# Ten projection units of the first mixer, each as seven block products

## The diff under test

The units `ab2` to `ab11` are each computed as 2 x 2 blocks (128 tokens or 512 inner rows by 256 columns) with seven block products in place of eight. VectorE forms four sums of token blocks once (`mix_tokens`), and for each unit four sums of weight blocks (`mix_weights`, `mix_last`). Four of the products accumulate one after the other in one PSUM bank, and ScalarE copies the bank out after each of them; VectorE adds the other partial results to the copies (`blend`). TensorE waits for those copies and sums before it goes on in a bank (`copied`, `combined`). The functions of a unit then read SBUF. The heads' products are placed inside units, as `fill` behind the second product and as `gap` behind the fifth; the first product of the next unit also stands in the gap.

```diff
...
+        token_mix = [by_chunk(yT[:, r:r + 2, :], P) for r in (8, 10, 14, 12)]
+        weight_mix = [[by_chunk(x[:, 4 * i:4 * i + 4, :], SEQ) for i in range(2)]
+                      for x in (rows_of(tok[:, 2, :, :]), feat[:, 0:8, :])]
+        conv_raw = rows_of(tok[:, 3, :, :])
...
+        def fast_job(name):
+            plan[name] = {b: uses[b] for b in range(4)}
+            fast[name] = len(fast)
+            for b in range(4):
+                fast_uses[b] = len(fast)
 
         flip = [0]
         mores = [More(layer) for layer in range(2)]
...
-        for n in (2, 3):
-            pair_job(f"ab{n}")
-        single_job("gate_cols")
-        pair_job("gate_rows")
-        job("fix", 5)
-        for n in (4, 5):
-            pair_job(f"ab{n}")
+        for n in range(2, 12):
+            fast_job(f"ab{n}")
+        job("gate_cols", 4)
+        job("gate_rows", 6, 7)
...
+        def fast_bank(name, part):
+            return bank[part or (0, 3)[fast[name] % 2]][:, 0:SEQ]
...
+        def place(name, t, c):
+            if name in tok_sets:
+                i, half = tok_sets[name]
+                return tok[:, i, t, half * 512 + c * SEQ:half * 512 + (c + 1) * SEQ]
+            m = {"ab6": 0, "ab7": 4}[name] + 2 * c
+            return conv_raw[:, m:m + 2, t * P:(t + 1) * P]
...
+            def product(name, part, x, y, first):
+                o = fast_bank(name, part)
+                for m in range(1 if name in tok_sets else 2):
+                    cols = slice(m * P, (m + 1) * P)
+                    for k in range(4):
+                        if name in tok_sets:
+                            last = nc.tensor.matmul(o, x[:, k, :], y[:, k, :], start=first and k == 0, stop=k == 3,
+                                                    skip_group_check=True)
+                        else:
+                            last = nc.tensor.matmul(o[:, cols], y[:, k, cols], x[:, k, :],
+                                                    start=first and m == 0 and k == 0, stop=k == 3,
+                                                    skip_group_check=True)
+                return last
...
+            def first_product(name, n):
+                b = (0, 3)[fast[name] % 2]
+                if plan[name][b]:
+                    pe.wait_ge(stored[b], plan[name][b])
+                if fast[name] > 1:
+                    pe.wait_ge(copied, 3 * (fast[name] - 1))
+                unit_in(n)
+                product(name, 0, token_block(0, 0), weight_block(n, 0, 0), True).then_inc(first_done, 1)
+            def other_products(name, n, fill=None, gap=None):
+                unit, sums = fast[name], mixes(name)
+                rest_in(n)
+                if plan[name][1]:
+                    pe.wait_ge(stored[1], plan[name][1])
+                if unit:
+                    pe.wait_ge(combined, 3 * unit - 2)
+                product(name, 1, token_block(0, 1), weight_block(n, 1, 0), True).then_inc(product_done, 1)
+                if fill:
+                    fill()
+                pe.wait_ge(weights_mixed, 4 * unit + 3)
+                pe.wait_ge(tokens_mixed, 3)
+                pe.wait_ge(first_copied, unit + 1)
+                product(name, 0, token_mix[1], sums[0], False).then_inc(product_done, 1)
+                if plan[name][2]:
+                    pe.wait_ge(stored[2], plan[name][2])
+                if unit:
+                    pe.wait_ge(combined, 3 * unit)
+                product(name, 2, token_mix[2], sums[1], True)
+                pe.wait_ge(copied, 3 * unit + 1)
+                product(name, 0, token_mix[0], weight_block(n, 0, 1), False).then_inc(product_done, 1)
+                if gap:
+                    gap()
+                pe.wait_ge(copied, 3 * unit + 2)
+                pe.wait_ge(tokens_mixed, 4)
+                product(name, 0, token_mix[3], weight_block(n, 1, 1), False).then_inc(product_done, 1)
+                pe.wait_ge(weights_mixed, 4 * unit + 4)
+                pe.wait_ge(combined, 3 * unit + 2)
+                product(name, 2, token_block(1, 1), weight_block(n, 1, 0), False).then_inc(product_done, 1)
...
+            first_product("ab2", unit_no(0, 2))
+            fold_groups("gates", "gate_sum", HEADS)
+            other_products("ab2", unit_no(0, 2), None, lambda: first_product("ab3", unit_no(0, 3)))
+            other_products("ab3", unit_no(0, 3), gate_turns, lambda: first_product("ab4", unit_no(0, 4)))
+            other_products("ab4", unit_no(0, 4), None, lambda: first_product("ab5", unit_no(0, 5)))
+            def first_ret_scores():
+                s_ret(0)
+                s_ret(1)
+            def first_ret_values():
+                router_fix()
+                y_ret(0)
+                y_ret(1)
+            def last_ret_scores():
+                first_product("ab7", unit_no(0, 7))
+                s_ret(2)
+                s_ret(3)
+            def last_ret_values():
+                y_ret(2)
+                y_ret(3)
+            def ret_turns():
+                y_turn(0, 0)
+                y_turn(0, 1)
+            def first_ml_scores():
+                first_product("ab11", unit_no(0, 11))
+                s_ml(0)
+                s_ml(1)
+            def first_ml_values():
+                y_ml(0)
+                y_ml(1)
+            def last_ml_scores():
+                s_ml(2)
+                s_ml(3)
+            other_products("ab5", unit_no(0, 5), first_ret_scores, lambda: first_product("ab6", unit_no(0, 6)))
+            other_products("ab6", unit_no(0, 6), first_ret_values, last_ret_scores)
+            other_products("ab7", unit_no(0, 7), last_ret_values, lambda: first_product("ab8", unit_no(0, 8)))
+            other_products("ab8", unit_no(0, 8), None, lambda: first_product("ab9", unit_no(0, 9)))
+            other_products("ab9", unit_no(0, 9), None, lambda: first_product("ab10", unit_no(0, 10)))
+            other_products("ab10", unit_no(0, 10), ret_turns, first_ml_scores)
+            other_products("ab11", unit_no(0, 11), first_ml_values, last_ml_scores)
...
+            def first_copy(name):
+                act.wait_ge(first_done, fast[name] + 1)
+                if name == "ab8":
+                    act.wait_ge(weights_mixed, 4 * fast["ab7"] + 4)
+                fn(place(name, 0, 0), held_part(name, 0), ACT.Copy).then_inc(first_copied, 1)
+            def sum_copy(name, *which):
+                for i in which:
+                    act.wait_ge(product_done, 5 * fast[name] + (2, 3, 4)[i])
+                    fn(place(name, *((1, 0), (1, 1), (0, 1))[i]), held_part(name, 0), ACT.Copy).then_inc(copied, 1)
...
+            def mix_tokens(*which):
+                half = lambda t, kh: hT[:, 4 * kh:4 * kh + 4, t * P:(t + 1) * P]
+                terms = ((half(1, 0), half(1, 1), ALU.add, 0), (token_mix[0], half(0, 0), ALU.subtract, 1),
+                         (half(0, 0), half(1, 0), ALU.subtract, 0), (half(0, 1), token_mix[1], ALU.subtract, 3))
+                for i in which:
+                    x, y, op, done = terms[i]
+                    dve.wait_ge(tokens_mixed, done) if done else None
+                    V.tensor_tensor(token_mix[i], x, y, op).then_inc(tokens_mixed, 1)
+            def unit_weights(name):
+                return ring[:, unit_no(0, int(name[2:])) % RING, :].rearrange("p (k n) -> p k n", k=KC)
+            def mix_weights(name):
+                unit, w, sums = fast[name], unit_weights(name), mixes(name)
+                n = unit_no(0, int(name[2:]))
+                dve.wait_ge(ring_full[n % RING], landed(n))
+                dve.wait_ge(ring_rest[n % RING], landed(n))
+                if unit:
+                    dve.wait_ge(product_done, 5 * unit - 2)
+                V.tensor_tensor(sums[1], w[:, 4:8, SEQ:], w[:, 0:4, SEQ:], ALU.subtract).then_inc(weights_mixed, 1)
+                V.tensor_tensor(w[:, 0:4, SEQ:], w[:, 0:4, SEQ:], w[:, 0:4, 0:SEQ], ALU.subtract) \
+                    .then_inc(weights_mixed, 1)
+                dve.wait_ge(weights_mixed, 4 * unit + 2)
+                V.tensor_tensor(sums[0], w[:, 4:8, SEQ:], w[:, 0:4, SEQ:], ALU.subtract).then_inc(weights_mixed, 1)
+            def mix_last(name):
+                unit, w, sums = fast[name], unit_weights(name), mixes(name)
+                dve.wait_ge(product_done, 5 * unit + 1)
+                dve.wait_ge(weights_mixed, 4 * unit + 3)
+                V.tensor_tensor(w[:, 4:8, 0:SEQ], w[:, 4:8, 0:SEQ], sums[0], ALU.subtract).then_inc(weights_mixed, 1)
+            def blend(name, *which):
+                unit = fast[name]
+                for i in which:
+                    dve.wait_ge(product_done, 5 * unit + (1, 3, 5)[i])
+                    if i == 0:
+                        dve.wait_ge(first_copied, unit + 1)
+                    else:
+                        dve.wait_ge(copied, 3 * unit + (2 if i == 1 else 1))
+                    o = place(name, *((0, 0), (1, 1), (1, 0))[i])
```

(245 more changed lines are left out.)

51 lines of the change are left out of this document (21 added, 30 removed).

## What the kernel has to compute

```python
def _mixer_ab(x, pos, w_in, ...):          # x: 256 x 1024
    proj = x @ w_in                        # 12 units of 512 columns, and 8 gate columns
    rq, rk, rv, rg, mq, mk, mv, mo, mi, mf = _split(proj, RET_SPLITS + ML_SPLITS)
    q = _rotary(_heads(rq, RET_H), pos)
    k = _rotary(_heads(rk, RET_H), pos) * RET_DK ** -0.5
    y_ret = _head_norm(_retention(q, k, _heads(rv, RET_H)), ...) * silu(rg)
    qk = silu(_causal_conv(concatenate([mq, mk]), ml_conv_w, ml_conv_b))
    ...
    h = _mlstm(q, k, v, i_pre, logf) * sigmoid(mo)
    y_ml = _head_norm(h, ML_H, ml_norm_g, True)
    return concatenate([y_ret, y_ml], axis=-1) @ w_out
```

## Baseline

| what | value |
|---|---|
| time, median of 3 runs (lowest to highest) | 990.93 us (989.57 to 992.8) |
| span of the profiled execution | 989.8 us |
| TensorE (PE) busy | 955.5 us, 97% |
| VectorE (DVE) busy | 299.3 us, 30% |
| ScalarE (ACT) busy | 224.1 us, 23% |
| chain that ended last | PE 83%, DMA 13%, DVE 2% |
| granted TensorE clock, mean | 0.997 |

### Profiler output for the unedited kernel

How to read it: one execution, slowest core, us unless ns; L and a number is a source line. 1 busy time by engine, 2 the same in 40 slices (tenths; PEclk the granted TensorE clock), 3 DMA queues, 4 the chain that set the end, 5 groups by cost and what they waited for, 6 DMA issues and landing times.

```text
span 989.8 us, 10007 instructions
## 1 busy us (share of the span) xinstructions
PE 955.5 (97%) x3984; PEld 512.0 (52%) x3984; DVE 299.3 (30%) x773; ACT 224.1 (23%) x466; POOL 15.4 (2%) x29
## 2 busy tenths in 40 slices
PE   8999999999999999989899999999998999999996
PEld 7644865554543355333384558887545333443322
DVE  4230261332421212120425334554325120131204
ACT  1020343220212012110302433432522111111101
POOL 2000000000000000000000000000000000000001
PEclk9999999999999999999999999999999999999998
DMA  8983424162889999999994424344646899999993
GB/s 266 337 310 114 171 85 170 43 232 108 333 341 404 421 421 422 399 418 421 396 387 163 147 86 170 133 166 142 239 171 256 336 400 422 419 421 411 419 418 151
DMA packets 65779, 278.84 MB, mean 282 GB/s; under 512 B 8852, under 2 KB 9216, under 8 KB 41920
## 3 DMA queue, kind: packets, MB, share of 16 engines
q1 hardware_dynamic: 63856, 271.60, 70.1%
q0 software_dynamic: 1872, 6.53, 1.8%
HBM read 277.04 MB, written 1.06 MB: 281 GB/s over the span
## 4 chain that ended last, share of the span: by engine, by line
PE 83%; DMA 13%; DVE 2%; issue 1%; ACT 1%; SPq 0%; DVEq 0%
PE bank L698 78%; DMA ring<-in_moe_w_up 10%; DMA ring<-in_moe_w_down 2%; PE bank L1070 2%; DMA ring<-in_w_in_ab 1%; PE bank L1075 1%; PE bank L1432 1%; PE bank L794 1%; ACT feat L1500 0%; PE bank L977 0%; PE bank L1018 0%; DVE stat L2282 0%; SPq L565 0%; DVE feat L2262 0%; DVE h L2524 0%
## 5 line engine op out<-in xcount | busy, mean ns | idle before, releaser
L698 PE MATMUL bank<-ring,hT 128*64 128x512 f32 (+1 forms) x800 | 272.9, 595 | 10.3 <-DMA ring<-in_moe_w_up 6.5
L698 PE MATMUL bank<-ring,feat 128*64 128x512 f32 (+1 forms) x1152 | 228.9, 595 | 3.3 <-ACT feat L1500 2.7
L698 PEld LDWEIGHTS bank<-ring,hT 128*64 128x64 f32 (+1 forms) x800 | 107.8, 162 | 153.9 <-issue 146.6
L698 PE MATMUL bank<-hT,ring 128*128 128x256 f32 x768 | 168.3, 380 | 1.6 <-DMA ring<-in_w_in_ab 1.6
L698 PEld LDWEIGHTS bank<-hT,ring 128*128 128x128 f32 x768 | 145.8, 191 | 21.6 <-DMA ring<-in_w_in_ab 2.4
L1500 ACT ACTIVATE feat<-bank 32x512 f32<-32x512 f32 (+3 forms) x128 | 60.9, 494 | 387.4 <-PE bank L698 242.8
L698 PEld LDWEIGHTS bank<-ring,feat 128*64 128x64 f32 (+1 forms) x1152 | 74.3, 131 | 143.0 <-issue 131.4
L698 PE MATMUL bank<-ring,yT 128*128 128x512 f32 x256 | 112.8, 595 | 0.0
L2272 DVE COPY feat<-bank 32x512 f32<-32x512 f32 (+1 forms) x56 | 38.5, 687 | 146.4 <-PE bank L698 145.8
L698 PEld LDWEIGHTS bank<-ring,yT 128*128 128x128 f32 x256 | 47.9, 190 | 55.3 <-issue 55.1
L2262 DVE TENSOR_TENSOR feat<-feat,bank 128x512 f32<-128x512 f32 x16 | 11.0, 689 | 174.2 <-PE bank L698 174.2
(11 more groups left out here) (251 smaller groups left out, 564.3 us busy)
## 6 DMA issues: line engine op xcount, KB each, us to landing
ring<-in_moe_w_up SPq DMA_DIRECT2D x60, 1024.0 KB, 16.3
ring<-in_moe_w_gate SPq DMA_DIRECT2D x56, 1024.0 KB, 14.4
ring<-in_moe_w_down SPq DMA_DIRECT2D x56, 1024.0 KB, 12.0
ring<-in_w_in_ab SPq DMA_DIRECT2D x24, 1024.0 KB, 9.3
ring<-in_w_in_cd SPq DMA_DIRECT2D x24, 1024.0 KB, 13.5
ring<-in_w_out_ab SPq DMA_DIRECT2D x8, 1024.0 KB, 6.0
ring<-in_moe_w_down SPq DMA_DIRECT2D x16, 512.0 KB, 17.2
ring<-in_w_out_cd SPq DMA_DIRECT2D x8, 1024.0 KB, 6.2
```

The source lines that it names most:

```text
L698: return nc.tensor.matmul(o, l, r, start=start, stop=stop)
```

## On the chip

New time over old: 0.9848, so faster.

| what | before | after |
|---|---|---|
| time, median of 4 runs each, run together | 991.87 us | 977.12 us (975.02 to 977.81) |
| ratio, 95% interval | | 0.9848 (0.983 to 0.9865) |
| span of the profiled execution | 989.8 us | 973.1 us |
| PE / DVE / ACT busy | 955.5 / 299.3 / 224.1 us | 940.3 / 358.4 / 233.2 us |

What follows compares the result with a forecast made beforehand. TensorE was taken to bound the first mixer, with everything behind it moving forward. 15 us of saved work less 7 us of waits made 8 us less: 983 us, between 975 and 992.

Steps and rivals of the forecast that it cites:

- TensorE bounds the mixer, and the rest follows: In the first mixer, 40 to 205 us, TensorE is busy all 165 us; its saving moves everything behind forward.
- TensorE's own work falls by 14 to 16 us: In the first mixer, eight token units (12.3 us, not 13.9) save 12.8 us, two feature units 1.3 us.
- VectorE doesn't bound on the whole: In the first mixer, 64 us of sums and adds join VectorE's 48: about 112 us in a stage of 150.
- I allow 5 us of waits there, and 2 us at `ab2`: TensorE waits for VectorE: 5 us around `ab6` to `ab8` (sums, retention head, convolution taps), 2 us behind `ab2`'s gate work.
- The tail doesn't wait: At the end of the first mixer the output projection covers the last heads, so no wait there.
- The forecast's strongest way to a loss: Copies, heads and sums wait for each other, about 2 us in each of ten units: 996 us; slower had chance 0.13.

## Looking back

### Why the prediction was right, and which step of it missed

The forecast was 983 us in a range of 975 to 992, faster with a chance of 0.74; measured were 977.12 us against 991.87. **The main cause of the gain is that TensorE, which was never idle in the first mixer, has seven block products to do where it had the work of eight.** With an eighth product put back into every unit, and everything else left, the kernel took 997.28 us: 20.2 us more, and above the 991.36 us of the kernel before beside it. The new order of heads and units gains nothing by itself.

- **TensorE bounds the mixer, and the rest follows: right.** Its busy time was the full 165 us before and 149.5 of 151 us after. The stage became 13.8 us shorter, the experts started 14.6 us earlier, and the median fell by 14.8 us. The other 0.8 us of the 14.6 was there ahead of the first fast unit (39.38 us in place of 40.17), where weights came in sooner; what brought that is not shown. The experts' saturated transfers didn't give the lead back: they start when TensorE frees their slots, the first of them at 169.30 us in place of 181.56.
- **TensorE's own work falls by 14 to 16 us: right.** A token unit was put at 12.3 us and took 12.1 (seven times 1.73). A feature unit, priced by the transposes at 13.4 us, took 12.5 (seven times 1.78), so 128-column products run at 0.111 us each. Summed over the timeline, with the heads' and gates' products and the wait taken out, the ten units took 138.4 us before and 122.7 after, 15.7 us less. Seventy products at 1.73 and 1.78 us would take 121.8 us; the other 0.9 us is some 0.1 us at each place where products on a smaller part of the array, such as the gates' (4*128), stand beside them (58.44 us: 3.55 us for a pair that elsewhere takes 3.45). One of the narrow instructions moves only 128 columns for each load of weights, and a load's own row is 192 ns, longer than the spacing of 111 ns; yet TensorE doesn't idle, so loads run beneath other work. The Trainium skill says in "TensorE: Matmul & The Clock Gate", section "Step-by-step: what each phase is for", that weight loads are pulled ahead of matmuls in flight where row groups or the weight buffer allow it. The trace agrees: the loads for the product that starts at 103.98 us begin at 103.87 us, and the matmuls ahead of it end at 104.14 us.
- **VectorE doesn't bound on the whole: right.** It came to 100 us in a stage of 150, where 112 were forecast: the sums and adds took 57.6 us in place of 64, as three of `ab2`'s sums (3.7 us) ran ahead of the stage, and the older work 42 in place of 48, as more of the last heads' work lies behind it. The sums were priced at 1.27 us, from an operation of another kind of the same width; they take 1.22. The Trainium skill's "VectorE: DVE Perf Modes", section "The TRN2 errata — SBUF-src ops pay a fixed extra latency per instruction", gives (N + 151) / 0.96 ns for an fp32 `tensor_tensor` add, by which an estimate for 1024 columns is 1.22 us. The trace agrees, with means of 1.216 to 1.225 us.
- **"I allow 5 us of waits there, and 2 us at `ab2`": this step missed.** TensorE was to wait 5 us for VectorE around `ab6` to `ab8`, where a unit's sums meet a retention head and the convolution's taps, and 2 us behind the gate work. The trace shows 0.9 us at `ab7`, counted from start to start, and none at `ab6`, `ab8` or `ab2`. The forecast set VectorE's work in such a unit against the 12.3 us of a unit's products. But the heads' products stand inside those units on TensorE too, 2.5 to 2.8 us at a time: from the second product of `ab6` to that of `ab7` TensorE ran for 18.0 us, and from there to that of `ab8` for 16.0 us with the wait. VectorE was nearly full there, busy for 16.6 us of the 18 from 110 to 128 us, and fell behind by 0.9 us only. At `ab2`, three of the four weight sums were done by 37.2 us, ahead of the unit's first product at 39.38 us. That these two things kept the waits small is read from the timeline; no run took either of them away alone.
- **"The tail doesn't wait": missed by 1.0 us.** The output projection does cover the last heads. But the value product of the last mLSTM head waits for the bank of the one two before it, which VectorE reads late, behind a normalisation and an add of the last unit.

With waits of 1.9 us in place of 7 and work of 15.7 us less in place of 15, the stage gained 13.8 us; the forecast said 8. So the time came out near the fast end of the range, by the one term that was mis-sized. Two runs show that the waits were small and what keeps them so. With the weight sums cut to an eighth in nine units the kernel took 976.46 us, the same as with them whole: the sums cost nothing that can be measured. With the next unit's first product and the scores moved out of the gap behind the fifth product to the unit's end, it took 999.45 us: every unit then waits some 0.5 us for ScalarE's copy, two wait about 3 us for VectorE's add, and in two stretches behind such waits the granted clock is 0.83 and 0.65 in place of 1.00. So it is that gap that keeps the waits small. The forecast's strongest way to a loss was round trips between engines, about 2 us in each of ten units, and 996 us. That kernel shows them, 16.3 us of waits in all though not evenly spread: the mechanism was real, and the order of the products kept it out.

VectorE's room is limited all the same. With 3.7 us more of sums in every unit, 134 us of VectorE work in the mixer in place of 100, the kernel took 995.53 us, which is no gain any more.

### What to carry to other kernels

Where TensorE is the bound and never idle, as here, seven products for eight are worth nearly what the columns say, and that is read beforehand from rows of the same shape; VectorE's sums were nearly free here because each had products of TensorE to hide under. What decided was not VectorE's share but each chain from a product through a copy and an add back to TensorE. So lay one independent product, or a head, into each of them, and weigh VectorE's load in a unit against all that TensorE does in the same stretch, not against the unit alone.

### What the runs showed of the hardware that was not expected

The granted clock fell without any wait. Behind `ab3`'s second product stand small gate products (four columns, or four partitions), and the products after them were slow in four of the five profiles with the new order. TensorE's timeline with its clock, first of the changed kernel, then of the one with short sums, which has no wait there either:

```profile
56.27 0.41 PE L972 MATMUL bank<-consts,spare 4*128 4x4 f32 x4
56.54 1.97 PE L746 MATMUL bank<-spare,consts 4*128 4x256 f32 x8
58.44 3.72 PE L813 MATMUL bank<-tok,yT 128*128 128x256 f32 x16
```

```profile
60.00:65.00 5.00, 5.00 (x24) 4.40 (x24) 0.59 (x2) 1.59 (x4) 0.00 (x0) 1.00 1.05 387
```

```profile
56.19 0.41 PE L972 MATMUL bank<-consts,spare 4*128 4x4 f32 x4
56.46 1.97 PE L746 MATMUL bank<-spare,consts 4*128 4x256 f32 x8
58.36 5.41 PE L813 MATMUL bank<-tok,yT 128*128 128x256 f32 x16
```

```profile
60.00:65.00 5.00, 5.00 (x18) 4.15 (x17) 0.00 (x0) 1.21 (x3) 0.00 (x0) 0.72 1.05 387
```

The same 16 instructions took 1.7 us longer, and the granted clock is 0.72 there instead of 1.00. With three sums more in each unit, where a wait of 0.85 us came on top, they took 6.69 us and the clock was 0.50 from 60 to 65 us, which is 1.2 GHz, the lower of its two levels:

```profile
60.00:65.00 5.00, 4.96 (x12) 3.97 (x13) 1.79 (x3) 1.14 (x3) 0.00 (x0) 0.50 1.05 387
```

That the small products bring the dip is not shown: the kernel before has them too, from 68.99 to 71.16 us, and its clock is 1.00 behind them in its one profile. The changed kernel's execution that was profiled (span 973.1 us, mean clock 0.998) was its fastest; two others had a clock of 0.996 and 0.994 and a span of 976.0 us. Whether this dip is what parts them can't be told without their traces.
